# Weight loads cut in pieces, one load moved, a scaling moved to ScalarE and squares reordered, in a fused decoder block on eight cores

## The diff under test

- w_out is loaded in four parts of 512 KB, one behind each of the gate weight loads 12 to 15; it was one load ahead of them.
- Each w_ffn_out block for the first two blocks of a half is loaded in four parts, one behind the w_ffn_in loads of each of groups 1 to 8; it was one load in group 3 and one in group 7.
- w_o_attn is loaded at step 139 and after the last phase move has landed; it was issued beside that move.
- The scaling of norm 2 is done by ScalarE; GpSimd keeps the root.
- Squares 0 to 3 of norm 1 come ahead of the first eviction on ScalarE, and after each eviction come the two squares that are one pair further on. The load of x(2) comes ahead of the last two ada weight rows.

```diff
-            square1(0)
-            square1(1)
+            for t in range(4):
+                square1(t)
             for pr in range(8):
                 norm1_ev(pr)
-                for t in (range(2, 5) if pr == 0 else range(2 * pr + 3, min(2 * pr + 5, NT))):
-                    square1(t)
+                if pr < 6:
+                    square1(2 * pr + 4)
+                    square1(2 * pr + 5)
...
+            def norm2_xs(k):
+                q.wait_ge(po_rs, po_rs.at(2, k))
+                if k >= 2:
+                    q.wait_ge(pe_tr, pe_tr.at(2, k - 2))
+                e.activation(out=XSF[k % 2], in_=X1[k], func=AF.Identity,
+                             scale=rsB[:, k:k + 1]).then_inc(ac_xs.sem, ac_xs.up(k))
...
                 if t < 8:
                     norm2_sq(0, t)
+                if 1 <= t <= 8:
+                    norm2_xs(t - 1)
                 if 3 <= t <= 10:
                     norm2_ev(0, t - 3)
...
                             if t_ < 8:
                                 norm2_sq(1, t_)
+                            if 1 <= t_ <= 8:
+                                norm2_xs(8 + t_ - 1)
                             if t_ >= 2:
                                 norm2_ev(1, t_ - 2)
...
             def norm2(k):
                 q.wait_ge(ac_ss, ac_ss.at(2, k))
                 rs(2, k, rsB, tvB, ssB[:, k:k + 1])
-                q.wait_ge(po_rs, po_rs.at(2, k))
-                if k >= 2:
-                    q.wait_ge(pe_tr, pe_tr.at(2, k - 2))
-                e.tensor_scalar(out=XSF[k % 2], in0=X1[k], scalar1=rsB[:, k:k + 1], scalar2=None,
-                                op0=ALU.mult).then_inc(po_xs.sem, po_xs.up(2, k))
...
-                        elif unit[1] == 3:
-                            q.wait_ge(pe_glu, pe_glu.at(3, 3, 2))
-                            e.dma_start(out=WOA, in_=woa3).then_inc(d_woa.sem, d_woa.up(by=16))
+                if g == 139:
+                    q.wait_ge(pe_glu, pe_glu.at(3, 3, 2))
+                    q.wait_ge(d_ug[1], d_ug[1].at(3))
+                    e.dma_start(out=WOA, in_=woa3).then_inc(d_woa.sem, d_woa.up(by=16))
...
             q.wait_ge(pe_gate, pe_gate.at('a', 7, 3))
-            e.dma_start(out=WOUT, in_=wout3).then_inc(d_wout.sem, d_wout.up(by=16))
             for k in range(12, 16):
                 load_wg(k)
+                i = 2 * (k - 12)
+                e.dma_start(out=WOUT[:, i:i + 2, :], in_=wout3[:, i:i + 2, :]).then_inc(d_wout.sem, d_wout.up(by=16))
...
-            def load_wo(k):
+            def load_wo(k, parts=range(4)):
                 hf, nq = k // 4, k % 4
                 s_ = k % 2
-                if k >= 2:
-                    k0 = k - 2
-                    q.wait_ge(pe_ff2, pe_ff2.at(k0 // 4, k0 % 4, 7))
-                else:
-                    q.wait_ge(pe_gate, pe_gate.at('c', 7, 3))
-                    q.wait_ge(dv_y, dv_y.at('c', 7, 3))
-                e.dma_start(out=WO[s_], in_=wfo3[:, :, nq * 256:(nq + 1) * 256]).then_inc(
-                    d_wo[s_].sem, d_wo[s_].up(k, by=16))
+                for i in parts:
+                    if k >= 2:
+                        k0 = k - 2
+                        q.wait_ge(pe_ff2, pe_ff2.at(k0 // 4, k0 % 4, 7))
+                    else:
+                        q.wait_ge(pe_gate, pe_gate.at('c', 7, 3))
+                        q.wait_ge(dv_y, dv_y.at('c', 7, 3))
+                    f0, f1 = i * NF // 4, (i + 1) * NF // 4
+                    e.dma_start(out=WO[s_][:, f0:f1, :], in_=wfo3[:, f0:f1, nq * 256:(nq + 1) * 256]).then_inc(
+                        d_wo[s_].sem, d_wo[s_].up(*((k,) if i == 3 else (k, i)), by=16))
...
-                    if g in (3, 7):
-                        load_wo(hf * 4 + g // 4)
+                    if 1 <= g <= 8:
+                        load_wo(hf * 4 + (g - 1) // 4, [(g - 1) % 4])
...
                 if w == 5:
                     load_x(0)
                     load_x(1)
-            for t in range(2, NT):
+                if w == 6:
+                    load_x(2)
+            for t in range(3, NT):
                 load_x(t)
```

More of the change, by code:

```diff
@@ L215, in program @@
         po_set, po_rs, po_step = sig("po_set"), sig("po_rs"), sig("po_step")
-        po_xs, po_wb, po_pw, po_cs = sig("po_xs"), sig("po_wb"), sig("po_pw"), sig("po_cs")
+        po_wb, po_pw, po_cs = sig("po_wb"), sig("po_pw"), sig("po_cs")
         pe_gt, pe_tr, pe_v = sig("pe_gt"), sig("pe_tr"), sig("pe_v")
@@ L224, in program @@
         ac_lam, ac_eb, ac_glu, ac_p, ac_o = sig("ac_lam"), sig("ac_eb"), sig("ac_glu"), sig("ac_p"), sig("ac_o")
-        ac_sq, ac_ant = sig("ac_sq"), sig("ac_ant")
+        ac_sq, ac_ant, ac_xs = sig("ac_sq"), sig("ac_ant"), sig("ac_xs")
         ac_ln, ac_var, ac_gate, ac_ff = sig("ac_ln"), sig("ac_var"), sig("ac_gate"), sig("ac_ff")
@@ L632, in norm2_tr @@
                     claim(banks.ring('tr2', pr, 1), dv_ht, 2, pr)
-                q.wait_ge(po_xs, po_xs.at(2, k))
+                q.wait_ge(ac_xs, ac_xs.at(k))
                 for kc in range(8):
@@ L1221, in _ @@
                         q.wait_ge(dv_x2, dv_x2.n)
-                        q.wait_ge(po_xs, po_xs.at(2, tg_))
+                        q.wait_ge(ac_xs, ac_xs.at(tg_))
                         e.tensor_tensor(out=X1[tg_][:, sl], in0=X1[tg_][:, sl], in1=wt,
```

## The program it belongs to

```python
# BATCH 8, SEQ 2048, D_MODEL 1024, 4 heads (two QK sets of 64, V 128), CONV_WIDTH 512, 31 taps, D_FF 2816, float32
ada = silu(c) @ w_ada + b_ada
sh1, sc1, gt1, sh2, sc2, gt2 = split(ada, 6)
h = rmsnorm(x, norm1_g) * (1.0 + sc1) + sh1
q, k, v, glu, gates = split(h @ w_in)                    # 512, 512, 512, 1024, 2048 columns
a = rmsnorm(diff_attention(q, k, v, lam, rel_bias), attn_sub_g) * (1.0 - lam_init)
a = a @ w_o_attn
u = causal_depthwise_conv(u_lin * sigmoid(u_gate), conv_w, conv_b)
cv = silu(layernorm(u, conv_ln_g, conv_ln_b)) @ w_o_conv + b_o_conv
y = sigmoid(g_attn) * a + sigmoid(g_conv) * cv
x = x + gt1 * (y @ w_out)
h2 = rmsnorm(x, norm2_g) * (1.0 + sc2) + sh2
fg, fu = split(h2 @ w_ffn_in, 2)
x = x + gt2 * ((silu(fg) * fu) @ w_ffn_out)
return rmsnorm(x, final_g)
```

## Where the time went without the edit

| what | core 0 (slowest) |
|---|---|
| spans of cores 0 to 7 | 1142.0, 1136.9, 1137.7, 1121.7, 1140.0, 1122.5, 1119.0, 1132.9 us |
| granted TensorE clock, cores 0 to 7 | 0.983 to 0.991 |
| busy: TensorE, VectorE, ScalarE, GpSimd | 89%, 52%, 38%, 27% |
| software DMA queue, share of 16 engines | 36.7%, 48.24 MB written |
| issue to landing, w_ffn_in, 512 KB as written | 10.5 us median (issue 0.88 us) |
| issue to landing, w_ffn_out, 1408 KB as written | 17.1 us median |
| issue to landing, phase move, 128 KB | 4.0 us median |
| eight FFN matmuls of 512 columns, in the chain of waits | 1.73 us |

### Profiler output for the unedited kernel

How to read it: one execution, slowest core, us unless ns; L and a number is a source line. 1 busy time by engine, 2 the same in 40 slices (tenths; PEclk the granted TensorE clock), 3 DMA queues, 4 the chain that set the end, 5 groups by cost and what they waited for, 6 DMA issues and landing times.

```text
span 1142.0 us, 19449 instructions; the slowest of 8 cores (1119.0 to 1142.0 us)
## 1 busy us (share of the span) xinstructions
PE 1013.1 (89%) x6644; PEld 553.3 (48%) x6644; DVE 598.8 (52%) x1076; ACT 437.1 (38%) x867; POOL 312.5 (27%) x417
## 2 busy tenths in 40 slices
PE   0379998998998699998998999898999999999996
PEld 0244554454544344443444444343689644444885
DVE  5464547557354348755787744343434743333335
ACT  1362767767786335633433111111253211111121
POOL 0241526426246620011029011110184212110013
PEclk9999999999999899998999999899999999999998
DMA  8994140500142242599563069698067559592345
GB/s 284 288 187 38 24 71 2 73 22 2 38 48 29 56 56 38 67 195 256 128 185 37 1 90 139 100 139 115 1 77 101 148 74 125 75 125 37 42 62 148
DMA packets 124864, 106.22 MB, mean 93 GB/s; under 512 B 36960, under 2 KB 109920, under 8 KB 124768
## 3 DMA queue, kind: packets, MB, share of 16 engines
q0 software_dynamic: 104832, 48.24, 36.7%
q1 hardware_dynamic: 19936, 56.75, 16.3%
HBM read 140.62 MB, written 8.39 MB: 130 GB/s over the span
## 4 chain that ended last, share of the span: by engine, by line
PE 67%; DMA 11%; DVE 7%; issue 5%; POOL 4%; ACT 3%; SPq 2%; DVEq 0%; ACTq 0%; POOLq 0%
PE ps L689 12%; PE ps L670 12%; PE ps L674 12%; PE ps L473 4%; DMA mem<-w_ffn_in 4%; PE ps L466 4%; PE ps L561 4%; PE ps L528 4%; DMA mem<-w_in 3%; PE ps L608 3%; PE ps L506 3%; DMA mem<-w_adaT 2%; PE ps L481 2%; PE ps L588 2%; POOL mem L1260 2%
## 5 line engine op out<-in xcount | busy, mean ns | idle before, releaser
L670 PE MATMUL ps<-mem 128*128 128x512 bf16 x704 | 169.6, 385 | 12.6 <-DMA mem<-w_ffn_in 12.6
L758 ACT ACTIVATE mem<-ps 128x1024 bf16<-128x1024 f32 (+1 forms) x144 | 140.4, 975 | 86.2 <-PE ps L506 84.6
L674 PE MATMUL ps<-mem 128*128 128x512 bf16 x704 | 166.9, 380 | 0.0
L855 ACT ACTIVATE mem<-ps 128x512 f32<-128x512 f32 x88 | 52.5, 597 | 281.1 <-PE ps L670 281.1
L689 PE MATMUL ps<-mem 128*128 128x256 bf16 x1408 | 155.3, 273 | 2.1 <-DVE mem L1197 2.1
L689 PEld LDWEIGHTS ps<-mem 128*128 128x128 bf16 x1408 | 137.1, 98 | 19.0 <-issue 3.0
L1191 DVE SCALAR_TENSOR_TENSOR mem<-mem,ps 128x512 f32<-128x512 f32 x88 | 60.5, 687 | 157.2 <-ACT mem L855 157.2
L670 PEld LDWEIGHTS ps<-mem 128*128 128x128 bf16 x704 | 69.0, 99 | 98.4 <-issue 19.2
L674 PEld LDWEIGHTS ps<-mem 128*128 128x128 bf16 x704 | 69.0, 98 | 84.3 <-issue 1.9
L528 PEld LDWEIGHTS ps<-mem 128*128 128x128 bf16 x1088 | 73.0, 98 | 42.6 <-issue 12.8
L528 PE MATMUL ps<-mem 128*128 128x129 bf16 x1088 | 85.4, 221 | 6.6 <-DVE mem L989 5.2
(11 more groups left out here) (128 smaller groups left out, 1389.5 us busy)
## 6 DMA issues: line engine op xcount, KB each, us to landing
mem<-w_ffn_in POOLq DMA_DIRECT2D x44, 512.0 KB, 10.5
mem<-x SPq DMA_DIRECT2D x32, 512.0 KB, 12.6
mem<-w_adaT SPq DMA_DIRECT2D x32, 512.0 KB, 6.1
mem<-w_ffn_out POOLq DMA_DIRECT2D x8, 1408.0 KB, 17.1
mem<-w_adaT SPq DMA_DIRECT2D x8, 1024.0 KB, 17.3
mem<-w_in POOLq DMA_DIRECT2D x32, 256.0 KB, 9.2
out<-mem SPq DMA_DIRECT2D x64, 128.0 KB, 2.2
mem<-mem SPq DMA_DIRECT2D x32, 128.0 KB, 4.0
```

What stands on the lines that cost most here:

```text
L670: I = e.matmul(bank(ba), lhsT=w[:, kc, fi * 128:(fi + 1) * 128], rhs=H2T[:, kc, sl], start=(kc == 0), stop=(kc == 7))
L674: I = e.matmul(bank(bu), lhsT=w[:, kc, 256 + fi * 128:256 + (fi + 1) * 128], rhs=H2T[:, kc, sl], start=(kc == 0), stop=(kc == 7))
L758: e.activation(out=PT[g % 4][:, :, 0:n], in_=two_banks(g)[:, :, 0:n], func=AF.Exp, scale=0.125).then_inc(ac_p.sem, ac_p.up(g))
```

## Expected

TensorE, busy 89% of the span, was taken to bound the kernel through its waits; the five terms (7, 5, 5, 7, 8) sum to 32 us less, to 1108, plus 3 us: 1111 us, range 1103 to 1122.

## Timing with the edit

New time over old: 0.9731, so faster.

The changed kernel took 1108.77 us median (1108.20 to 1110.91) beside 1139.51 us for the kernel before in the same job (1138.74 to 1141.45). The ratio is 0.9731, 95% interval 0.9713 to 0.9749: 30.7 us less. The prediction said 1111 us, 1103 to 1122.

A forecast was written before the change was run, and what follows sets the result against it.

The forecast's parts named there:

- TensorE's waits set the time: Whole kernel: TensorE is busy 89% of the span, so its waits matter; the change touches five, 88.5 us on the slowest core.
- FFN, 8 us forecast: First FFN stage: of 12.6 us waiting for w_ffn_in, 8 us go with w_ffn_out loaded in pieces.
- The step on capacity: FFN loads: a w_ffn_in group plus a piece is 1376 KB, takes 13.2 us and just fits the group's 13.8 us.
- w_out, 5 us forecast: Gate weights: queued behind the whole of w_out they cost 5.7 us; with w_out in pieces, 5 us go.
- Phase move, 5 us forecast: Phase move beside the w_o_attn load: of 9.1 us waiting, the move's own 4.0 us stay and 5 us go.
- Norm 1, 7 us forecast: Norm 1: with squares one pair ahead, the chain fits under the value matmuls; net 7 us less.
- 15.5 us of waiting recur per pair: Norm 1: of 53.3 us waiting, 37.8 are the start and stay; 15.5 recur through a square on ScalarE in each pair's chain.
- x(2), loaded ahead of the last ada weights, moves the start back by 1 to 2 us: Start of norm 1: loading x(2) ahead of the last ada weights moves the start back by 1 to 2 us.
- Norm 2, 7 us forecast: Norm 2: TensorE waits 7.8 us behind GpSimd's scaling; ScalarE has room for it, so 7 us go.
- Three us added for waits that reappear and for the clock under a denser TensorE: Whole kernel: 3 us added to 1108 us for reappearing waits and the clock under a denser TensorE, giving 1111 us.
- The fastest core gains too but does not set the end: Fastest core, 1119.0 us: hardly any load waits but all norm and move waits, so it gains too without setting the end.
- The feared case: FFN: each piece delays its group, 16 groups each 1.9 us over, 30 us in all, giving 1146 us; slower given 0.02.

## Afterwards

### Why the prediction was right in its total and wrong in two of its terms

The changed kernel took 30.7 us less, where 29 were forecast. The main cause is that w_ffn_out and w_out are loaded in pieces between the loads that are needed at once. These two edits alone, on the kernel before, gave a ratio of 0.984 (0.9813 to 0.9866), 18.2 us of the 30.7. With w_ffn_out alone put back whole, the changed kernel took 10.3 us more; with w_out put back whole, 6.2 more; with the old order of norm 1's squares, 5.6 more; with w_o_attn loaded beside the phase move again, 5.1 more; with norm 2's scaling on GpSimd again, 0.6 more. Each of these differences is uncertain by some 3 to 4.5 us. They add up to 27.8 of 30.7. The runs undo the cutting of a load and its new place together; whether w_out, left whole but placed behind the last gate weight load, would do as well was not tried.

That the total came out so near is in part luck. By these runs the terms for norm 2 (7 us forecast, 0.6 measured) and norm 1 (7 and 5.6) were too large by 7.8 us together, those for the two weight loads (13 and 16.5) too small by 3.5, and the 3 us taken off the gain for reappearing waits and the clock made up for most of what was then too large.

- **TensorE's waits set the time.** Right. The stage without such a wait, gate a, kept its length (90.2 us before and after), and the stages that lost a wait became shorter.
- **FFN, 8 us forecast.** The mechanism was right: a 1408 KB load of w_ffn_out ahead of the next group's w_ffn_in pushed it past the 13.8 us that a group's matmuls last. The whole load put back costs 10.3 us, and on the formerly slowest core the first FFN stage went from 170.6 to 154.9 us. The step on capacity, that a group and a piece take 13.2 us and just fit, was wrong in its condition. They took some 11 us on four cores and 14 to 15 on the other four, more than the 13.8 on most of these, and still no wait stayed: the piece stands behind the group's two w_ffn_in loads, TensorE needs only those, and on the slowest core they had landed after 12.0 us. That leaves little room. With pieces and norm 2's scaling back on GpSimd, one core waited 2.4 us for a w_ffn_in load and its FFN stage lasted 160.2 us; with the pieces alone, one waited 2.1 us. The term also left out that a wait costs more than its idle time: 12.6 us of waiting went and the stage became 15.7 us shorter. This is TensorE of the kernel before on its slowest core:

```profile
722.06 3.57 PE L670 MATMUL ps<-mem 128*128 128x512 bf16 x8 [5.53 <-DMA mem<-w_ffn_in]
725.43 2.50 PE L674 MATMUL ps<-mem 128*128 128x512 bf16 x8
...
729.49 1.89 PE L674 MATMUL ps<-mem 128*128 128x512 bf16 x8
```

  Behind 5.53 us of idleness, 16 matmuls took 2.3 us more than their 3.78: the granted clock was 0.50 of full speed from 722.0 to 725.4 us, the level of 1.2 GHz. Over the first FFN stage it was 0.97 of full speed before (646.5 to 817 us) and 1.00 after, in the windows of the changed kernel's core 0:

```profile
623.00:778.00 155.00, 153.98 (x722) 70.72 (x719) 73.87 (x118) 26.27 (x44) 22.79 (x26) 1.00 0.74 107
```

  The Trainium skill, in "DMA: Bandwidth & Descriptors", section "Queues, rings and completion order", says that each DMA engine goes round robin between the queues that it has work for, and its section "Two DMAs through the same engine are not ordered" that within one queue of one engine descriptors start in order. The trace agrees: both weights go through GpSimd's one queue, and behind the whole load the pair's second w_ffn_in load took 18.3 us to land, where the median of the stage was 10.8.
- **w_out, 5 us forecast.** The gate weights no longer queue behind the whole of w_out. Right in kind and within the uncertainty in size: 6.2. The stage of gate c went from 91.0 to 83.1 us on the slow core, 7.9 for a wait of 5.7; behind that wait eight matmuls took 3.57 us where they take 1.89.
- **Phase move, 5 us forecast.** Right in size: 5.1. The step was that the move waits beside the w_o_attn load and that its own time, 4.0 us, stays. With that load moved away the four transfers landed after 3.2 us instead of 9.9, the wait fell from 9.1 to 2.0 us, and the stage became 8.8 us shorter on one core and about 6 on the slowest. The w_o_attn load, issued later, was not waited for.
- **Norm 1, 7 us forecast.** The stage became 6.6 us shorter (41.9 to 35.3), and 5.6 show in the total. With the squares a pair ahead the chain fits under the value matmuls: right, from the first value matmul on no wait of the transposes is left. But the step that 15.5 us of waiting recur per pair misreads the waits. Of the kernel before, this is TensorE at the start, and one of the waits that recur:

```profile
48.30 1.01 PE L435 MATMUL ps<-mem 128*128 128x128 bf16 x8 [8.59 <-DVE mem L901]
49.90 1.01 PE L435 MATMUL ps<-mem 128*128 128x128 bf16 x8 [0.59 <-DVE mem L901]
...
62.14 0.61 PE L435 MATMUL ps<-mem 128*128 128x128 bf16 x8 [1.19 <-DVE mem L901]
```

  and of the changed kernel, on the same core:

```profile
46.73 1.86 PE L435 MATMUL ps<-mem 128*128 128x128 bf16 x16 [7.41 <-DVE mem L913]
```

  So 9.2 of the 15.5 us belong to the start, and 7.4 of them stayed; only 6.3 us recurred, in six waits of 0.7 to 1.2 us, and these went. The 7 us came near because the forecast took less than half of the 15.5 without giving a reason.

  The step that x(2), loaded ahead of the last ada weights, moves the start back by 1 to 2 us is half right: the scale of norm 1 was ready 2.6 us later (mean of eight cores 42.3 us before, 44.9 after), but the first value matmul was not (51.0 and 50.9), as two squares no longer stand between the first eviction and the next scaling. What holds that matmul now is its weights: 1.0 to 2.2 us of waiting for w_in on each core.
- **Norm 2, 7 us forecast: wrong.** The step was that GpSimd's scaling was what TensorE waited for and ScalarE had room. In the first half the wait only changed its name: 5.4 us behind GpSimd became 5.9 behind ScalarE, 4.6 of them behind its eviction, and the stage went from 65.6 to 66.9 us. As the timelines show it, VectorE's residual additions, 3.2 us per tile, started 6.6 us behind TensorE and then ran for 20 us without a pause: they feed the square, and ScalarE's eviction stands behind the square in its list. In the second half the scaling on ScalarE was worth some 3 us, but only against a cost that the pieces bring: GpSimd has to issue eight loads there ahead of a scaling, and w_ffn_out in four parts takes it 3.53 us instead of 1.45. With the pieces and the scaling on GpSimd that part of the kernel took 326.1 to 328.1 us in two kernels, against 323.2 to 324.3 with the scaling on ScalarE; before, with neither, it took 322.7 to 325.7. With the scaling put back on GpSimd the total moved by 0.6 us.
- **Three us added for waits that reappear and for the clock under a denser TensorE: half right.** Waits did reappear, behind ScalarE in norm 2 and 1.0 to 2.2 us for the first value weights. The clock part was wrong in sign: the granted clock rose, from 0.983 to 0.991 over the cores to 0.992 to 0.996, as the slow stretches stood behind waits and several of those went.
- **The fastest core gains too but does not set the end.** Right: it fell by 16.4 us, the formerly slowest by 40.4. All cores now have the same few waits and end within 5 us of each other.
- **The feared case**, every piece delaying its group by 1.9 us, did not come about in the profiled execution of the changed kernel: no core waited for w_ffn_in.

### What to carry to other kernels

Where one queue carries both what is needed next and what is needed much later, cut the late load and put a part behind each urgent one; first check on the slowest core that the urgent loads of a period land within the period. Count a TensorE wait of some us as its idle time plus the slow matmuls behind it. Before moving work off an engine that TensorE waits for, look for what feeds that engine: if the producer is busy without a gap, the wait moves to the next name, and loads cut in pieces lengthen the issuing engine's own list.

### What was not expected of the hardware

- The same short wait can lower the clock on one core and not on another. In the changed kernel both core 0 and core 4 waited 2.0 to 2.1 us for the phase move, and the rest of their waits there were alike; from 365 to 400 us the granted clock was 1.00 on core 0 and 0.90 on core 4:

```profile
365.00:400.00 35.00, 29.64 (x204) 15.26 (x203) 16.23 (x25) 13.91 (x27) 21.15 (x23) 1.00 0.49 83
```

```profile
365.00:400.00 35.00, 28.88 (x193) 15.00 (x196) 15.85 (x24) 12.72 (x25) 22.61 (x24) 0.90 0.37 65
```

  The stage lasted 298.1 us on core 0 and 301.4 on core 4, which then was the slowest core of the run. The Trainium skill's "TensorE: Matmul & The Clock Gate", section "Part 1: The HAM clock gate (the "warmup" mystery)", says that the gate watches how busy the array is on a clock of its own that does not start with the kernel; that fits, and no run here tests it.
- The same loads are slow on some cores and fast on others. In the changed kernel a piece of w_ffn_out took 9.1 to 9.8 us to land on four cores and 11.8 to 13.3 on the other four.
- Which cores wait long for weights changed from run to run. Core 6 hardly waited in the kernel before (0.6 us for w_ffn_in) and waited 6.6 us with w_ffn_out put back whole. The slowest core's time holds the worst case of all eight, so a load with little slack costs more than a typical core shows.
